# Expert weights in one tensor, a new order of blocks, earlier loads, and routing divided between attention rounds

## The diff under test

The three weight tensors become one, so that a refill is one indirect DMA of whole rows. Slot 0 is marked as owned and never refilled. The order of blocks is S0, O0, S1, S2, S3, S4, O1, O2, then S5, O3, S6, O4 and so on. Weight loads 2 and 3 go ahead of the first gathers, 4 between them, and 5 after block O0. VectorE works on the first blocks between parts of the index work, and the last four table parts become one series of 32 matmuls after block 2. The scratch of the index work and the buffers of attention are placed elsewhere in memory, so that SyncE and GpSimd begin attention's first loads and additions before the barrier. At the start the spatial-gating weights (wsTf, bs8) load later and the value weights Wv after the key weights. The second half of the routing, `route3`, runs in the odd round, with both choices in one operation.

```diff
-    we_d = [din("w1r", [NE * 128, 4096]), din("w3r", [NE * 128, 4096]), din("w2r", [NE * 128, 4096])]
+    we_d = din("w132r", [NE * 128, 12288])
...
-            order = []
-            for i in range(NE + 2):
...
+            order = [("S", 0), ("O", 0), ("S", 1), ("S", 2), ("S", 3), ("S", 4), ("O", 1), ("O", 2)]
+            for i in range(5, NE + 2):
                 if i < NE:
                     order.append(("S", i))
-                if i >= 2:
-                    order.append(("O", i - 2))
...
-            pe.wait_ge(wkv_in, 48)
+            pe.wait_ge(wif_in, 16)
             gates(0)
             norm_bc(0)
             cums(0)
             gates_T(0)
             scales_bc(0)
+            pe.wait_ge(wkv_in, 16)
             for s in range(PS):
                 for i in range(8):
                     key_tile(s, i)
+                    if s == 0 and i == 0:
+                        pe.wait_ge(wkv_in, 32)
...
+            def table_rest():
+                pe.wait_ge(oneh, 8)
+                pe.wait_ge(ob_v, 3)
+                for i in range(32):
+                    ins = pe.matmul(table_bank(4), lhsT=loB[:, i, :], rhs=hiB[:, i // 8, i % 8, :], start=i == 0, stop=i == 31)
...
-                pe.wait_ge(w_in[e % NW], 96 * (e // NW) + (48 if kind == "S" else 96))
+                replaced = e // NW + (kind == "O") - (e % NW == 0 and (kind, e) != ("S", 0))
+                pe.wait_ge(w_in[e % NW], 48 * (e // NW + 1) + 16 * replaced)
...
-                if n == 0:
-                    for b in range(4, 8):
-                        table_part(b)
                 down(n)
+                if n == 2:
+                    table_rest()
...
+            def route3(b):
+                cs = slice(4 * b, 4 * b + 4)
                 for k in range(2):
-                    rstep_(dve.scalar_tensor_tensor(out=flat(m01[k]), in0=flat(incl), scalar=float(k + 1), in1=flat(msk),
+                    rstep_(dve.scalar_tensor_tensor(out=m01[:, k, :, :].rearrange("p a b -> p (a b)"), in0=flat(incl), scalar=float(k + 1), in1=flat(msk),
                                                     op0=ALU.is_equal, op1=ALU.mult))
-                for k in range(2):
-                    for dst, src in ((pk, posb[:]), (ek, biota[:, 0:NE].unsqueeze(1).to_broadcast([128, 4, NE])),
-                                     (gate2, ml2[:])):
-                        rstep_(dve.tensor_tensor(out=tmpd[:], in0=m01[k][:], in1=src, op=ALU.mult))
-                        rstep_(dve.tensor_reduce(out=dst[:, cs, k], in_=tmpd[:], axis=AX.X, op=ALU.add))
+                for dst, src in ((pk, posb[:].unsqueeze(1)), (ek, biota[:, 0:NE].unsqueeze(1).unsqueeze(1)),
+                                 (gate2, ml2[:].unsqueeze(1))):
+                    rstep_(dve.tensor_tensor(out=tmpd[:], in0=m01[:], in1=src.to_broadcast([128, 2, 4, NE]), op=ALU.mult))
+                    rstep_(dve.tensor_reduce(out=dst[:, cs, :].rearrange("p a b -> p b a"), in_=tmpd[:], axis=AX.X,
+                                             op=ALU.add))
                 f8 = slice(8 * b, 8 * b + 8)
...
                 if w >= 3 and w % 2:
+                    route3(w // 2 - 1)
                     one_hot(w // 2 - 1)
...
+            route3(3)
             one_hot(3)
             add_table(3)
-            make_indices(0, NE)
-
-            rstep_(dve.tensor_tensor(out=cmp1[:], in0=runcnt[:].unsqueeze(2).to_broadcast([128, NE, 16]),
+            make_indices(0, NE + 1)
...
+            rstep_(dve.memset(own[:, 0:1], 1.0))
...
+            hidden(0)
...
+            hidden(1)
+            copy_down(0)
             for b in range(4, 8):
                 one_hot(b)
-                if b > 4:
-                    add_table(b - 1)
-            add_table(7)
-            make_indices(NE, NBLK)
-            def hidden(n):
-                dve.wait_ge(up_ps, 2 * n + 2)
-                dve.wait_ge(silu_rdy, n + 1)
-                if n >= 2:
-                    dve.wait_ge(dn_ps, 2 * (n - 1))
-                dve.tensor_tensor(out=flat(hgT[n % 2]), in0=banks[2 * (n % 2) + 1][:], in1=slt[n % 2][:],
-                                  op=ALU.mult).then_inc(hg_rdy, 1)
-
-            def copy_down(n):
-                dve.wait_ge(dn_ps, 2 * n + 2)
-                if n >= NOB:
-                    dve.wait_ge(ob_st[n % NOB], 16 * (n // NOB))
-                dve.tensor_copy(out=ob[n % NOB][:, 512:1024], in_=banks[5][:]).then_inc(ob_v, 1)
-
-            hidden(0)
-            for n in range(NBLK):
+            hidden(2)
+            copy_down(1)
+            hidden(3)
+            copy_down(2)
+            add_table(4)
+            make_indices(NE + 1, NBLK)
+            for n in range(3, NBLK):
...
-            pool.dma_start(out=Wif[:], in_=w_in_v[:, :, 4096:4104]).then_inc(wkv_in, 16)
+            pool.dma_start(out=Wif[:], in_=w_in_v[:, :, 4096:4104]).then_inc(wif_in, 16)
             pool.dma_start(out=Wk[:], in_=w_in_v[:, :, 1024:2048]).then_inc(wkv_in, 16)
-            pool.dma_start(out=Wv[:], in_=w_in_v[:, :, 2048:3072]).then_inc(wkv_in, 16)
             pool.wait_ge(setup, N_SETUP)
             pool.wait_ge(const_in, 16 * N_CONST)
-            for s in range(2):
-                for kc in range(8):
-                    scale_x(s, kc)
+            for kc in range(8):
+                scale_x(0, kc)
+            pool.wait_ge(wkv_in, 16)
+            pool.dma_start(out=Wv[:], in_=w_in_v[:, :, 2048:3072]).then_inc(wkv_in, 16)
+            for kc in range(8):
+                scale_x(1, kc)
...
-            barrier(pool, 0)
 
             def load_weights(e):
                 for m in range(3):
-                    pool.dma_start(out=wring[e % NW][:, m, :], in_=we_d[m][e * 128:(e + 1) * 128, :]).then_inc(w_in[e % NW], 16)
+                    pool.dma_start(out=wring[e % NW][:, m, :], in_=we_d[e * 128:(e + 1) * 128, m * 4096:(m + 1) * 4096]).then_inc(w_in[e % NW], 16)
 
             def replace_weights(e):
-                for m in range(3):
-                    pool.indirect_dma_start(
-                        out=wring[e % NW][:, m, :], out_offset=None, in_=we_d[m][:, :],
-                        in_offset=bass.IndirectOffsetOnAxis(ap=idxWi[:, e:e + 1], axis=0), bounds_check=last_row,
-                        oob_is_err=False).then_inc(w_in[e % NW], 16)
+                pool.indirect_dma_start(
+                    out=flat(wring[e % NW]), out_offset=None, in_=we_d[:, :],
+                    in_offset=bass.IndirectOffsetOnAxis(ap=idxWi[:, e:e + 1], axis=0), bounds_check=last_row,
+                    oob_is_err=False).then_inc(w_in[e % NW], 16)
...
+                if c == 2:
+                    barrier(pool, 0)
...
-            for e in range(2, NW):
+            for e in (2, 3):
                 load_weights(e)
...
-            for e in range(NW):
-                gather_rows("S", e)
+            gather_rows("S", 0)
+            gather_rows("O", 0)
+            gather_rows("S", 1)
+            gather_rows("S", 2)
+            load_weights(4)
+            gather_rows("S", 3)
+            gather_rows("S", 4)
+            pool.wait_ge(dn_ps, 2 * (place[("O", 0)] + 1))
+            gather_rows("S", NW)
+            load_weights(NW)
+            scatter_rows("S", 0)
+            scatter_rows("O", 0)
             pool.wait_ge(dest_rdy, 5)
-            gather_rows("O", 0)
-            for e in range(3, NE + 5):
-                if e < NW:
-                    pool.wait_ge(dn_ps, 2 * (place[("S", e - 3)] + 1))
-                else:
-                    pool.wait_ge(dn_ps, 2 * (place[("O", e - 5)] + 1))
+            gather_rows("O", 1)
+            for e in (1, 2):
+                pool.wait_ge(dn_ps, 2 * (place[("S", e)] + 1))
+                replace_weights(e)
+                gather_rows("O", e + 1)
+                scatter_rows("S", e)
+            for e in range(NW + 1, NE + 5):
+                pool.wait_ge(dn_ps, 2 * (place[("O", e - 5)] + 1))
                 if e - 3 < NE:
                     replace_weights(e - 3)
                 if e - 2 < NE:
                     gather_rows("O", e - 2)
                 if e - 3 < NE:
                     scatter_rows("S", e - 3)
-                if e >= NW:
-                    scatter_rows("O", e - 5)
-                if NW <= e < NE:
+                scatter_rows("O", e - 5)
+                if e < NE:
                     gather_rows("S", e)
                     load_weights(e)
...
-            for t, d in ((gmix, gmix_d), (bif, bif_d), (convw, convw_d), (convb, convb_d), (pmask, pmask_d), (bs8, bs_d),
-                         (wsTf, wsT_d)):
+            for t, d in ((gmix, gmix_d), (bif, bif_d), (convw, convw_d), (convb, convb_d), (pmask, pmask_d)):
...
-                    for t, d in ((mhg, mhg_d), (sgug, sgug_d), (bgate, bgate_d)):
+                    for t, d in ((wsTf, wsT_d), (bs8, bs_d), (mhg, mhg_d), (sgug, sgug_d), (bgate, bgate_d)):
...
-            barrier(sp, 0)
...
+            sp.wait_ge(h_mul, 64)
+            sp.wait_ge(g_pre, 64)
```

(104 more changed lines are left out.)

5 lines of the change are left out of this document (removed).

## The program it belongs to

```python
x = x + hybrid_mixer(rmsnorm(x, g_mix), ...)                 # mLSTM and spatial gating, 8200 projected columns
x = x + memory_cross_attention(rmsnorm(x, g_x), rmsnorm(mem, g_mem), w_xq, w_xkv, w_xo)
x = x + hierarchical_moe(rmsnorm(x, g_moe), ...)
return rmsnorm(x, g_f)

def hierarchical_moe(xn, w_rg, b_rg, w_re, b_re, w1, w3, w2):
    g_idx = argmax(xt @ w_rg + b_rg)                         # 1 of 4 groups
    top_v, top_i = top_k(e_logits[g_idx], 2)                 # 2 of its 8 experts
    gate = p_g * softmax(top_v)
    # tokens are sorted by expert into blocks of 128 rows, each block of one expert
    block: silu(xb @ w1[e]) * (xb @ w3[e]) @ w2[e]           # w1, w3: 1024 x 512; w2: 512 x 1024
    y = sum_k gate_k * out_k
```

## Baseline

| what | value |
|---|---|
| measured time | 2562.15 us, median of 3 (2553.81 to 2566.27) |
| profiled execution | 2550.28 us, span 2549.2 us (cores 2517.7 to 2549.2) |
| busy share PE / DVE / ACT / POOL | 70% / 48% / 43% / 35% |
| chain that ended last | PE 31%, DMA 26%, DVE 16%, issue 13%, POOL 7% |
| DMA queue of GpSimd (q0) | 72144 packets, 160.55 MB, 36.9% of 16 engines |
| one routing operation on VectorE, 128x128 f32 | about 290 ns |

### Profiler output for the unedited kernel

How to read it: one execution, slowest core, us unless ns; L and a number is a source line. 1 busy time by engine, 2 the same in 40 slices (tenths; PEclk the granted TensorE clock), 3 DMA queues, 4 the chain that set the end, 5 groups by cost and what they waited for, 6 DMA issues and landing times.

```text
span 2549.2 us, 43960 instructions; the slowest of 8 cores (2517.7 to 2549.2 us)
## 1 busy us (share of the span) xinstructions
PE 1773.5 (70%) x13168; PEld 1108.0 (43%) x13368; DVE 1217.3 (48%) x2494; ACT 1086.0 (43%) x1955; POOL 886.6 (35%) x1001
## 2 busy tenths in 40 slices
PE   0798888988887987978974786742666666556640
PEld 0354444544443443444432555532555555445530
DVE  0567666656657567477461466665111111111118
ACT  1577767656654554545542544510212221112214
POOL 3434434433242541640533323010434443444320
PEclk9899999989999999999986887875878888788875
DMA  8577676877422622523418532127599999999959
GB/s 176 136 149 149 150 172 142 158 152 225 158 103 80 228 99 96 190 96 116 149 63 252 155 112 71 50 76 137 110 180 177 185 186 189 192 192 182 205 173 342
DMA packets 142981, 391.99 MB, mean 154 GB/s; under 512 B 34458, under 2 KB 65562, under 8 KB 120480
## 3 DMA queue, kind: packets, MB, share of 16 engines
q0 software_dynamic: 72144, 160.55, 36.9%
q1 hardware_dynamic: 56784, 186.67, 21.8%
q10 hardware_dynamic: 13824, 41.95, 4.8%
HBM read 680.56 MB, written 87.03 MB: 301 GB/s over the span
## 4 chain that ended last, share of the span: by engine, by line
PE 31%; DMA 26%; DVE 16%; issue 13%; POOL 7%; ACT 4%; DVEq 1%; SPq 1%; ACTq 0%; POOLq 0%
PE bank L556 9%; DMA s_wring_<-w2r 8%; PE bank L536 6%; DMA s_wring<-w2r 6%; DVE s_cacc L1612 5%; PE bank L955 4%; DMA s_xTs<-xT_seq 4%; PE bank L662 2%; DMA s_yin<-x1s 2%; PE bank L836 2%; DMA s_rowS<-xn3d,s_row_i 1%; PE bank L969 1%; DVE s_Cm L1630 1%; PE bank L780 1%; POOL s_xTb L2159 1%
## 5 line engine op out<-in xcount | busy, mean ns | idle before, releaser
L1612 DVE SCALAR_TENSOR_TENSOR s_cacc<-s_pre,s_convw,s_cacc 128x512 f32<-128x512 f32 x480 | 369.6, 770 | 34.8 <-DVE s_cacc L1612 1.4
L556 PE MATMUL bank<-s_wsb,s_xTb 128*128 128x512 bf16 x1491 | 353.3, 384 | 35.0 <-DMA s_wsb<-wst 8.5
L2090 DVE TENSOR_TENSOR s_hgT<-bank,s_silu 128x512 bf16<-128x512 f32 x64 | 44.2, 692 | 530.6 <-PE bank L955 530.6
L2159 POOL TENSOR_SCALAR s_xTb<-s_xTs,s_gmix 128x512 bf16<-128x512 f32 x128 | 211.0, 1649 | 152.9 <-DMA s_xTs<-xT_seq 148.5
L955 PE MATMUL bank<-s_xbT,s_wring_ 128*128 128x128 bf16 x2304 | 165.8, 244 | 121.0 <-DMA s_wring_<-w2r 121.0
L556 PEld LDWEIGHTS bank<-s_wsb,s_xTb 128*128 128x128 bf16 x1536 | 146.5, 99 | 196.4 <-issue 49.1
L955 PE MATMUL bank<-s_xbT,s_wring 128*128 128x128 bf16 x1792 | 138.4, 253 | 121.8 <-DMA s_wring<-w2r 96.3
L955 PEld LDWEIGHTS bank<-s_xbT,s_wring_ 128*128 128x128 bf16 x2304 | 161.1, 111 | 123.2 <-issue 123.2
L1058 ACT ACTIVATE s_cacc<-s_pre,s_convb,s_convw 128x512 f32<-128x512 f32 x160 | 129.6, 810 | 169.0 <-DVE s_pre L1602 168.6
L536 PE MATMUL bank<-s_xTb,s_Wk 128*128 128x512 bf16 x736 | 190.7, 400 | 5.2 <-ACT s_mnT L1198 2.7
L556 PE MATMUL bank<-s_Wv,s_xTb 128*128 128x512 bf16 x746 | 183.9, 386 | 7.4 <-DVE s_pre L1602 5.7
(11 more groups left out here) (314 smaller groups left out, 3329.9 us busy)
## 6 DMA issues: line engine op xcount, KB each, us to landing
s_wsb<-wst SPq DMA_DIRECT2D x74, 1024.0 KB, 5.2
s_xt<-xseq ACTq DMA_DIRECT2D x64, 512.0 KB, 5.8
s_xTs<-xT_seq SPq DMA_DIRECT2D x128, 256.0 KB, 5.1
s_wring_<-w1r POOLq DMA_DIRECT2D x18, 1024.0 KB, 13.3
s_wring_<-w3r POOLq DMA_DIRECT2D x18, 1024.0 KB, 19.5
s_wring_<-w2r POOLq DMA_DIRECT2D x18, 1024.0 KB, 24.8
wst<-w_in POOLq DMA_DIRECT2D x16, 1024.0 KB, 15.8
s_wring<-yk SPq DMA_DIRECT2D x32, 512.0 KB, 12.9
```

Of the source, the lines that this page charges most:

```text
L556: ins = pe.matmul(bk[:], lhsT=xin(s)[:, kc, c * 128:(c + 1) * 128], rhs=w[:, kc, off:off + 512], start=kc == 0, stop=kc == 7)
L1612: dve.scalar_tensor_tensor(out=cacc[n % 4][:], in0=pre[n % 4][:, j:j + 512], scalar=convw[:, ci, j:j + 1], in1=cacc[n % 4][:], op0=ALU.mul ...
L2159: pool.tensor_scalar(out=xin(s)[:, kc, :], in0=xTs[n % 2][:], scalar1=gmix[:, kc:kc + 1], scalar2=None, op0=ALU.mult).then_inc(xTb_rdy, 1)
```

## Forecast, written ahead of the run

No single engine was taken to bound the kernel; the path waits for DMA at the start, seam and routing-to-expert gap, with the later expert loop DMA-bound. Terms 35 + 5 + 15 + 6 + 4 = 65 us, 2562 to 2497 us, range 2465 to 2532.

## On the chip

The kernel now needs 1.1% less time.

The change took 2535.04 us (median of 5, 2520.12 to 2605.7) against 2556.92 us before (median of 5); the ratio is 0.9892, 95% interval 0.9846 to 0.9939. That is about 1%, or 22 to 28 us, where 65 us were forecast, and 3 us above the range. Executions in which a whole die ran at a lower clock are left out of every ratio, though not of the medians (the 2605.7 is one), and of a second set of four executions of the change two remain, 2508.42 and 2511.17 us, where the kernel before, run beside it, took 2556.74 us. The first set is thus 22 to 28 us faster than before, the second 46 to 48.

The account below looks back on a forecast made before the run.

Parts of the forecast that it names:

- The seam into attention: Between mixer and attention: starting gx, query weights and the first x and y ahead of the barrier should give 15 us.
- The gap between routing and expert loop: From routing to steady expert loop: about 58 us of DMA time unused, 20 to 28 estimated left, so 35 us gained.
- strongest rival: Expert 6's load waits for block O1, moved routing delays odd rounds: end near 2575 us; slower by over 0.5%: chance 0.02.
- Never refilling slot 0: Start of expert loop: avoids the refill of expert 0's slot that held the second block 15.99 us; part of the 35 us.
- The refills: Expert loop: two of three indirect refills per expert go; when saturated only their DMA time counts, 5 us in all.
- The start: Kernel start: the 14.27 us wait for wsTf leaves the set-up and value weights are put off; counted as 6 us.
- The routing: Routing rounds: six small VectorE operations fewer per four chunks, about half the rest moved to odd rounds; 4 us.
- Its first half: Expert loop: expert 6's load hangs on block O1, whose indices VectorE makes between blocks, costing what the early load gives.
- Its second half: Routing: the moved work delays the odd rounds' transposes by 10 us each.

## Looking back

### Why the prediction was wrong

It forecast 65 us as a sum of five terms, to 2497 us. Measured were 2535.04 us against 2556.92 (ratio 0.9892). Stage by stage, on the mean of the cores and without the mixer, the gain is 45 to 46 us, in two profiled executions of the change. So 20 us of the forecast are missing in the stages, and some 20 more in the first set of executions, which has the 2535.04 us. No run puts back the order of blocks, the slot that is never refilled, or the earlier loads between mixer and attention by itself; their shares are read from the stages. Blocks are counted from 0; block 12 holds the first rows of expert 7 and block 60 those of expert 31, before and after.

**The main cause of the gain** is where the expert loads stand around the routing, and how many indirect refills there are. With the load of expert 4 put back ahead of the first row gathers, the stretch from the router to the first block grew from 49 to 65.2 us (before: 66.6) and nothing of it came back until block 12. With three refills per slot in place of one, the expert stage was 8 us longer on cores 0 to 5 and 14 on the mean of all eight. The seam into attention gave another 13 us (17.7 to 4.5 us).

**The gap between routing and expert loop (35 us forecast): the mechanism was right, its size was not.** The 58 us of idle DMA time were read rightly; 58.0 us is also the mean over the cores from the last router matmul to block 12. Of them 36.3 us stayed where 20 to 28 had been estimated. The step that failed is that with expert 5's load behind block O0 little idle time would be left. Up to block O1 it holds: the idle time fell from 47.0 to 11.3 us. But expert 6's load waits for block O1, and from O1 to block 12 the queues now stand idle for 17.4 us instead of 1.9. The forecast had named this dependency in its strongest rival and put it at nothing in its sum.

A second step failed on core 4, which was the slowest in the first set. Never refilling slot 0 was to remove the wait of 15.99 us. It did not remove the refill: core 4 alone has an expert whose third block needs one, and its 128 rows of 24576 bytes now go to slot 1, from 1802 to 1819 us. The gather of block O2, issued behind them, took 20.51 us, TensorE transposes those rows ahead of block O1's matmuls, and O1 began 59.2 us after the first block (49.5 to 53.2 on the other cores). Core 4 reached block 12 13 us behind the mean of the others, as before (125.2 against 112.4; before 130.7 against 117.2). Of the 22 to 24 us gained up to block 12, 15 to 17 are the place of load 4 and 2 to 5 the single refills; the new order of blocks and the untouched slot 0 are left with 2 to 4. So this term gave about 19 us instead of 35.

**The refills (5 us forecast): undersized.** They are worth 8 us on cores 0 to 5, and 14 on the mean with cores 6 and 7, which were slower by more than the refills explain. The reasoning "in a saturated loop only their DMA time counts" fits the middle: from block 12 to 60 three refills cost 3 to 5 us on the mean of all cores and 1 us on cores 0 to 5. GpSimd's queue went from 72144 to 62784 packets over the span. Between 1900 and 2400 us core 4 had 15198 packets of 4 bytes before and 8559 after, at 10.3 and 11.2 ns each; spread over 16 engines that is 9.7 and 6.0 us, 3.7 less. The Trainium skill, "DMA: Bandwidth & Descriptors", section "Bandwidth", gives about 10.5 ns per packet for a load of 4 KB in 64 packets, counted over the whole transfer; the 10.3 and 11.2 ns here are the time of one packet on its engine, so the trace does not test that figure. What was missed are the two ends of the loop, where the queues are not full: 2 to 5 us ahead of block 12, where the idle DMA time was 40.7 us instead of 36.3, and 5 us behind block 60.

**The seam into attention (15 us forecast): right.** 13.2 us, about the same in all six profiled executions that have the earlier loads: from the last projection to the first transpose 4.3 to 4.6 us instead of 17.7. The wait for the gain vector gx is gone; the longest wait for a y load stayed (22.87 us, before 22.05).

**The start (6 us forecast): the failed step is that an earlier first supertile carries to the end.** The gate matmuls of the first supertile came 12 us earlier, those of the second at 77.8 us instead of 76.5. TensorE's waits of 62.3 us for x became 49.2 us for x and 13.4 us for the value weights Wv. With the new start alone the kernel before was not faster (ratio 0.998, 0.9944 to 1.0017).

**The routing (4 us forecast): two parts with opposite signs.** The step that half of the routing can move to the odd rounds at a gain failed. Putting it back into the even round, with the merged operations kept, made three rounds 4 to 8 us shorter than in the change (113.6 us against 117.4 to 121.5) and 3 to 5 us shorter than before. So dividing the work loses what the rest of the change gains there. That the rest is the merging is not shown by a run of its own, and six operations fewer are less than six times 0.3 us, as a merged one takes 0.43 or 0.44 us. In the division both places lie between the same two router results, and in the odd round the work stands in front of the copy that TensorE waits for.

**The measured executions: unforeseen.** In the profiled execution of the change the mixer, where the program after the second supertile is the same, was 15 us longer on the mean and 35 us on core 4, the slowest. Core 4 spent 160 us of it at a granted clock of 0.5 (the 1.2 GHz level) against 106 us before, and further spells, 44 us over the span, at 0.8125. That third value stands in the records of this execution alone and only on cores 4 to 7, 43 to 100 us on each. Counted as time at 0.5 that loses as much, core 4 has 177 us in the mixer against 106. Over 64 cores in eight profiled executions the length of the stretch rises by 0.60 us for each us so counted (correlation 0.92). The Trainium skill, "TensorE: Matmul & The Clock Gate", section "Terms", gives the penalty of such time as its length times the missing share, here one half; 0.60 is somewhat above it. The same kernel, run again, had 101 us so counted on the mean instead of 135, no slow mixer, and 2508.42 and 2511.17 us. With the start undone, and with Wv not put off, the times in that set were 2517.94 and 2517.4 us, no lower, so the new start is not what slowed it. The three other executions of the first set (2520.12 to 2535.04 us) left no trace; the granted clock of their cores, 0.872 to 0.874 on the mean, lies between the 0.870 of the profiled one and the 0.876 and 0.877 of the second set, so for them the clock is the likely cause and not a shown one. On the mean over the cores the change is 46 us below the kernel before in the second set (2490.6 against 2536.4 us), and 38 us in the first (2497.1 against the 2534.7 of the profiled execution before). Whether the change makes a low clock in the mixer more frequent is open: cores with 130 us or more at 0.5 were seen in three of the six profiled executions with the earlier loads for attention and in neither of the two without them.

The strongest rival, an end near 2575 us, did not come. Its first half, that expert 6's load hangs on block O1, is real at 17.4 us of idle time instead of 1.9, less than the 35.7 us that the early loads took away ahead of it. Its second half, that the moved routing holds up the odd rounds, is real at 4 to 8 us for three rounds instead of 10 us each.

### What to carry to other kernels

A small transfer that starts a long dependent chain goes ahead of bulk loads in the queue: one expert's load (3 MB as it lands) behind the gather instead of ahead of it gave 16 us, and a later gather, left behind a refill of the same size, took 20 us on the one core where that refill moved rows. A wait read from the slowest core can be that core's alone: the refill that the change meant to avoid was real on one core of eight and only changed its slot. When work is moved to "even out" two rounds, look for the next result that the bounding engine waits for; if both places lie ahead of the same one, nothing is evened out, and the place nearer to it is the worse. An earlier start is a gain only as far as the second stage also starts earlier.

### What the runs showed of the hardware

Indirect DMA rows whose index is out of bounds are not free: they appear as packets of 4 bytes at some 10 ns each. With three refills per slot in place of one, a core's GpSimd queue had 71712 packets instead of 62784. Of these 8928, 7936 are the 128 rows of 62 refills, and the other 992 are 16 for each. In the full loop that is at most a few microseconds, and at its end TensorE still waits for the refill (12.8 us with three, 8.4 us with one, on core 4).

In one unchanged stage of 1260 us the time at a granted clock of 0.5 lay between 85 and 160 us by core and execution, and the length of the stage between 1252 and 1302 us. In one execution of eight, one die also had spells at 0.8125. The Trainium skill, "TensorE: Matmul & The Clock Gate", section "Part 1: The HAM clock gate", names a level of 13/16 for a die once three of its cores run dense matmuls; here the seven other executions, with the same work on every core, show none. On eight cores the slowest draw sets the time, so a change of 1% can't be read from one execution's slowest core; the stretches of all cores show it.
